# Four weight blocks of the second modulation scale, moved in one weight stream

## The chip, the cores and the metric

The kernel runs on the 8 cores of one Trainium2 chip. Each core computes 64 of the 512 token rows. The cores don't exchange data; each reads all the weights from memory for itself. The metric is the device time of the slowest core, in microseconds. A profile is one execution, recorded on every core, and its page shows the slowest one.

## The reference, cut to what matters

```python
mod = silu(c) @ w_ada + b_ada                       # six vectors of 1024
shift1, scale1, gate1, shift2, scale2, gate2 = split(mod, 6)
xn   = rmsnorm(x, g_pre1) * (1 + scale1) + shift1
proj = xn @ w_in                                    # pool channels | latents | gate A | gate B
y_pool = multiscale_pool(...) @ w_pool_o            # "mixer A"
y_mla  = latent_attention(...) @ w_mla_o            # "mixer B"
merged = sigmoid(gate_a) * y_pool + sigmoid(gate_b) * y_mla
h   = x + gate1 * rmsnorm(merged @ w_out, g_post1)
xn2 = rmsnorm(h, g_pre2) * (1 + scale2) + shift2    # scale2: the four blocks of this case
q   = xn2 @ w_query                                 # 8 heads, product keys
# top 16 of 128x128 experts a head; each pick gathers one row of expert_u and expert_v
y   = sum over the 128 picks of a token: gate * gelu(xn2 . u) * v
out = h + gate2 * rmsnorm(y, g_post2)
```

## The kernel before, in words

**The stream.** All large weights come through one ring of 8 buffers, 1 MB each (`ring`). SyncE (SP) issues one transfer for each of the 50 entries of the list `STREAM`, in its order (L341). From the ninth on it first waits until the block 8 places earlier was used: `s_ada` for an "A" block, `s_wused` for a "W" block. "A" blocks are parts of `w_ada`; VectorE (DVE) takes them in `ada_block(i)` (L603): two multiply-adds of 128x1024 elements for a block of the row-wise vectors. "W" blocks are taken by TensorE (PE) through `weights(b)`, in number order.

Counting from 0, the stream has at its places 24 and 25 the last two gate blocks (W8, W9); at 26 to 29 the blocks A16 to A19 of scale2; at 30, 31 `w_pool_o` (W10, W11, called `W_PO`); at 32, 33 `w_mla_o` (`W_MO`); at 34 to 37 `w_out` (W14 to W17, `W_OUT`); at 38 to 45 `w_query` (W18 to W25); at 46 to 49 the blocks A20 to A23 of gate2. One transfer that is not in the ring, the 1 MB of keys (`key_sb`), is issued by SP right behind block `W_QUERY - 1`, that is W17, and lies in the same queue.

**Modulation rows.** When the four blocks of a vector are summed over rows of partitions, `ada_sum_rows(n)` on PE adds the partitions up with a matrix of ones (two matmuls of 128x512, and two more that spread a gain vector, where the vector has one), and `ada_rows(vec)` on DVE copies the gain out of PSUM and combines it (two operations of 128x512; for shift2 one). n = 2 is scale2. The order of all instructions of an engine is written out by hand; semaphores tie the engines.

**Around the change.** PE: second half of gate B, sums for shift2, `W_PO` matmuls, sums for scale2, `W_MO` matmuls, transposes of the merged rows, `W_OUT` in two halves of two blocks, folds of squares, transposes of `xn2`, `w_query` in four pairs. DVE: blocks A15 to A19 with the gate1 and shift2 rows between, the products of mixers and gates (L756, L759, L761), `xn2` and `h` of the output projection (L584, L773), `xn2` of the second norm (L584, L777), then `route(0)`, which picks the first 16 experts of each token.

**Experts.** GpSimd (POOL) issues the expert gathers, 1 MB each, 61 whole ones and 6 halves (L407, L417), into 8 buffers `raw`. The first waits for `route(0)`; from the ninth on each waits until PE has added the slot 8 places earlier. For each slot DVE makes the dot products (L851), ScalarE (ACT) the weight (L553, L557, L561), PE the sum (L874). The last slot is followed by the final norm and the store.

Of the kernel before, what the change touches and what calls it, by code (L numbers as in the profile page):

```python
# [38 lines left out]
W_GATE = W_POOL + KH  # L39
W_PO = W_GATE + 2 * 2 * KH  # L40
W_MO = W_PO + 2
W_OUT = W_MO + 2
W_QUERY = W_OUT + 2 * KH
# [4 lines left out]
SHIFT1, SCALE1, GATE1, SHIFT2, SCALE2, GATE2 = range(6)  # L48
# [2 lines left out]
N_A = KH * len(CHUNKS) + 4 * len(ROW_VECS)  # L51
A_ROWS = KH * 4
A_LAST = N_A - 2 * KH

STREAM = [("A", i) for i in range(A_ROWS)] + [("W", 0), ("W", 1)]
X_AFTER = (("A", 0), ("A", 3))
# [3 lines left out]
STREAM += [("W", W_GATE + 2), ("W", W_GATE + 3), ("A", A_ROWS + 5), ("W", W_GATE + 4), ("W", W_GATE + 5)]  # L60
for _i in range(6, 8, 2):
    STREAM += [("A", A_ROWS + _i + _j) for _j in range(2)] + [("W", W_GATE + _i + _j) for _j in range(2)]
STREAM += [("A", i) for i in range(A_ROWS + W_PO - W_GATE, A_LAST)]
STREAM += [("W", i) for i in range(W_PO, W_QUERY)]
STREAM += [("W", i) for i in range(W_QUERY, N_W)]
STREAM += [("A", i) for i in range(A_LAST, N_A)]
PLACE = {block: j for j, block in enumerate(STREAM)}
# [25 lines left out]
LATE_ADA = (6, 9, 12, 15)  # L93
assert len(LATE_ADA) == N_A - A_LAST
NWD = 4

def build(nc, xa_in, cg_in, b_ada, wstream, lat_w, tab_in, k_upT, row_in, keys, expert_uv, out):
    base = (nc.sbuf_base + 31) // 32 * 32
    ctx = ExitStack()  # L100
    with ctx:
        def sem(name):
            return ctx.enter_context(nc.semaphore(name))
# [132 lines left out]
        s_mod = sem("mod_rows")  # L236
# [86 lines left out]
        def ring_ready(kind, b):  # L323
            j = PLACE[kind, b]
            return s_ring[j % RING], 16 * (j // RING + 1)

        def ring_slot(kind, b):
            return PLACE[kind, b] % RING

        def multiplied(b):  # L330

            return s_wused, b + 1
# [240 lines left out]
        def _(dve):  # L573
# [3 lines left out]
            def link(ins):  # L577

                count[0] += 1
                ins.then_inc(s_chain, 1)  # L580
                dve.wait_ge(s_chain, count[0])
# [7 lines left out]
            def ada_block(i):  # L589

                dve.wait_ge(*ring_ready("A", i))
                place = ring[:, ring_slot("A", i), :, :]
                if i < A_ROWS:
                    q, kh = divmod(i, KH)
                    vec, half = CHUNKS[q]
                    m = mod[:, vec, halves[half]]
                    terms = [(place[:, k, :], 4 * kh + k) for k in range(4)]
                else:
                    q, part = divmod(i - A_ROWS, 4)
                    m = mod[:, ROW_VECS[q], :]  # L600
                    terms = [(place[:, 2 * k:2 * k + 2, :].rearrange("p k n -> p (k n)"), 2 * part + k) for k in range(2)]
                for n, (rows_in, k) in enumerate(terms):
                    last = v.scalar_tensor_tensor(m, rows_in, csm[:, 2, k:k + 1], m, ALU.mult, ALU.add)  # L603
                    if n < len(terms) - 1:
                        link(last)
                last.then_inc(s_ada, 1)
                dve.wait_ge(s_ada, i + 1)
# [12 lines left out]
            def ada_rows(vec):  # L620

                n = (GATE1, SHIFT2, SCALE2, GATE2).index(vec)
                dve.wait_ge(s_adp, n + 1)
                m, s = mod[:, vec, 0:HALF], bank[ROWS_BANK[n]][:]
                if vec == SHIFT2:
                    last = v.tensor_copy(m, s)
                else:
                    link(v.tensor_copy(m, bank[GAIN_BANK[n]][:]))
                    last = v.scalar_tensor_tensor(m, s, 1.0 if vec == SCALE2 else 0.0, m, ALU.add, ALU.mult)
                last.then_inc(s_mod, 1)  # L630
# [115 lines left out]
            v.tensor_copy(oT[:], bank[6][:, 0:PAIRS * TOK].rearrange("p (k t) -> p k t", k=PAIRS)).then_inc(s_oT, 1)  # L746
            ada_rows(GATE1)
            ada_block(15)
            ada_block(16)
            ada_rows(SHIFT2)  # L750
            for i in range(17, A_LAST):
                ada_block(i)

            dve.wait_ge(*multiplied(W_PO + 1))
            dve.wait_ge(s_sg, 2)
            v.tensor_tensor(sg[:, 0, :], bank[2][:], sg[:, 0, :], ALU.mult).then_inc(s_ma, 1)  # L756
            ada_rows(SCALE2)
            dve.wait_ge(*multiplied(W_MO + 1))
            link(v.tensor_tensor(sg[:, 1, :], bank[3][:], sg[:, 1, :], ALU.mult))  # L759
            dve.wait_ge(s_ma, 1)  # L760
            v.tensor_tensor(sg[:, 0, :], sg[:, 0, :], sg[:, 1, :], ALU.add).then_inc(s_mg, 1)  # L761
            dve.wait_ge(s_mod, 2)

            def rstd_rows(col, n):
# [6 lines left out]
            link(scaled(xn2[:], bank[2][:], rstd_rows(SSZ, 5), mod[:, GATE1, 0:HALF]))  # L771
            dve.wait_ge(s_h0, 2)
            v.tensor_tensor(h[:], h[:], xn2[:], ALU.add).then_inc(s_h1, 1)  # L773
            dve.wait_ge(s_h1, 1)
            dve.wait_ge(s_mod, 3)
            link(scaled(xn2[:], h[:], rstd_rows(SSH, 6), mod[:, SCALE2, 0:HALF]))
# [71 lines left out]
            for n in range(SLOTS):  # L848
# [5 lines left out]
                if n in LATE_ADA:  # L854
                    ada_block(A_LAST + LATE_ADA.index(n))
                if n == LATE_ADA[-1] + 4:
# [15 lines left out]
        def _(pe):  # L872
            def matmul(o, l, r, first, last):
                return nc.tensor.matmul(o, l, r, start=bool(first), stop=bool(last))  # L874
# [33 lines left out]
            def ada_sum_rows(n):  # L908

                vec = (GATE1, SHIFT2, SCALE2, GATE2)[n]  # L910
                pe.wait_ge(s_ada, A_ROWS + 4 * (n + 1))
                if GAIN_BANK[n]:

                    pe.wait_ge(s_rows, 16)
                    for e in range(2):
                        matmul(bank[GAIN_BANK[n]][tiles[e], :], ones[0:1, 0:TOK], gains[:, GAINS.index(vec), halves[e]],
                               True, True)
                for e in range(2):
                    last = matmul(bank[ROWS_BANK[n]][tiles[e], :], ones[:, 0:TOK], mod[:, vec, halves[e]], True, True)
                last.then_inc(s_adp, 1)  # L920
# [52 lines left out]
            def packed(lhsT, b, o, k0, first, final):  # L973

                w = [weights(b), weights(b + 1)]
                for j in range(4):
                    for e in range(2):
                        last = matmul(o[tiles[e], :], lhsT(k0 + j), w[e][:, j, :], first and j == 0, final and j == 3)
                        if j == 3:
                            last.then_inc(s_wused, 1)  # L980
# [97 lines left out]

            packed(lambda k: ypT[:, k, :], W_PO, bank[2], 0, True, True)  # L1080
            pe.wait_ge(s_mod, 2)
            ada_sum_rows(2)
            pe.wait_ge(s_oT, 1)
            packed(lambda k: oT[:, k, :], W_MO, bank[3], 0, True, True)

            def turn(rows, o, n, signal):
                for k in range(n):
                    last = nc.tensor.transpose(o[:, k * P:(k + 1) * P], rows[:, k * P:(k + 1) * P], ident)  # L1088
                last.then_inc(signal, 1)
# [7 lines left out]
            def fold_squares(col, n):  # L1097
                pe.wait_ge(s_sq, n)
                matmul(bank[7][:, 0:1], fold, stat[:, col:col + 1], True, True).then_inc(s_ss, 1)

            fold_squares(SSZ, 1)
            fold_squares(SSH, 2)
            pe.wait_ge(s_xn2, 1)
            turn(xn2[:], bank[3], 4, s_xtr)

# [158 lines left out]
```

## Time and profile before

Median of 3 runs: 394.9 us (394.32 to 396.25). The profiled execution took 395.39 us; its slowest core's span is 393.0 us, and the other 2.4 us lie around the span.

| | busy us | share of span |
|---|---|---|
| PE | 246.5 | 63% |
| DVE | 217.3 | 55% |
| ACT | 105.9 | 27% |
| POOL | 86.0 | 22% |
| DMA queue of POOL (gathers), q0 | | 50.7% of 16 engines' span |
| DMA queue of SP, q1 | | 45.3% of 16 engines' span |

A number in square brackets behind an instruction is the time for which its engine had been idle, and what ended it. "issue" in a chain is time in which the engine waited for nothing that the profile shows.

### The profile page before, as it was taken

Reading aid. Unit: us, or ns where it says so; the run is one execution under the profiler, and the core shown is the slowest. Engines: PE = TensorE matmul, PEld = TensorE weight load, DVE = VectorE, ACT = ScalarE, POOL = GpSimd, SP = SyncE. Lnnn points to the kernel's source line nnn. Section 1 sums busy time; section 2 is a strip of 40 time slices with the busy share of each in tenths; the row PEclk is TensorE's granted clock in tenths of the full one; section 3 lists DMA queues with packets and bytes.
Section 4 is the critical chain, followed back from the end, with each engine's and each line's share of the span. In section 5 each row is a group of like instructions: output and inputs, shape, how many; then the busy total and the mean of one; then the engine's idle time right before and its main releaser. Section 6 shows DMA issues by size and latency. Waiting matters only on the chain.

```text
span 393.0 us, 3081 instructions; the slowest of 8 cores (390.2 to 393.0 us)
## 1 busy us (share of the span) xinstructions
PE 246.5 (63%) x969; PEld 95.9 (24%) x969; DVE 217.3 (55%) x438; ACT 105.9 (27%) x292; POOL 86.0 (22%) x92
## 2 busy tenths in 40 slices
PE   0528689999752973984427566574662555666963
PEld 0528585435210222442002001010100110000110
DVE  2779728878483213170398666973349733343352
ACT  1342203122300022232207222072220622222324
POOL 4024020000000000025114443136321253322500
PEclk9956688899985897799555855657555585555698
DMA  7999999999999999999999999999999999999991
GB/s 196 316 333 319 302 358 318 339 335 343 341 339 339 336 342 333 343 329 341 334 340 337 330 330 343 324 346 328 338 337 337 333 333 329 325 334 334 332 301 57
DMA packets 18133, 126.76 MB, mean 323 GB/s; under 512 B 2035, under 2 KB 2307, under 8 KB 3523
## 3 DMA queue, kind: packets, MB, share of 16 engines
q0 software_dynamic: 9648, 67.11, 50.7%
q1 hardware_dynamic: 8290, 59.30, 45.3%
q10 hardware_dynamic: 180, 0.16, 0.1%
q14 instruction: 8, 0.07, 0.1%
q8 instruction: 7, 0.11, 0.1%
HBM read 126.31 MB, written 0.26 MB: 322 GB/s over the span
## 4 chain that ended last, share of the span: by engine, by line
DMA 52%; PE 23%; DVE 13%; ACT 5%; issue 3%; POOL 2%; SPq 2%; POOLq 0%; DVEq 0%
DMA raw<-in_expert_uv,eidx 29%; PE bank L874 20%; DMA ring<-in_wstream 18%; DMA raw<-in_expert_uv,last_idx 5%; DVE mod L603 3%; DVE raw L851 2%; PE bank L924 2%; SPq L341 1%; POOL raw L407 1%; ACT wd L561 1%; POOL raw L417 1%; ACT L553 1%; ACT L539 1%; ACT wg L557 1%; DVE cand L819 1%
## 5 line engine op out<-in xcount | busy, mean ns | idle before, releaser
L874 PE MATMUL bank<-raw,wd 128*64 128x512 f32 x256 | 107.7, 953 | 87.1 <-ACT wd L561 84.3
L851 DVE SCALAR_TENSOR_TENSOR raw<-raw,xn2d 128x1024 f32<-128x1024 f32 x64 | 77.9, 1224 | 93.0 <-DMA raw<-in_expert_uv,eidx 89.8
L407 POOL DMA_INDIRECT raw<-in_expert_uv,eidx x61 | 65.4, 1072 | 236.9 <-DVE eidx L826 118.7
L603 DVE SCALAR_TENSOR_TENSOR mod<-ring,csm,mod 128x512 f32<-128x512 f32 (+1 forms) x64 | 66.0, 1031 | 10.8 <-DMA ring<-in_wstream 5.3
L874 PEld LDWEIGHTS bank<-raw,wd 128*64 128x64 f32 x256 | 19.2, 191 | 173.5 <-ACT wd L561 160.3
L553 ACT ACTIVATE gel<-actv 128x1 f32<-128x1 f32 x64 | 12.9, 201 | 136.3 <-DVE raw L851 136.3
L874 PE MATMUL bank<-ring,xw 128*64 128x512 f32 (+1 forms) x80 | 26.2, 695 | 1.2 <-DMA ring<-in_wstream 1.2
L561 ACT ACTIVATE wd<-keep,wg 128x64 f32<-128x64 f32 x64 | 22.2, 347 | 2.1
L557 ACT ACTIVATE wg<-gate,gel 128x1 f32<-128x1 f32 x64 | 18.8, 294 | 2.1
L874 PE MATMUL bank<-ring,xn2T 128*64 128x256 f32 x128 | 17.2, 430 | 0.7 <-ACT xn2T L521 0.7
L924 PE MATMUL bank<-latw,xa 128*128 128x160 f32 x64 | 13.4, 377 | 5.8 <-ACT xa L450 5.8
L874 PE MATMUL bank<-ring,ypT 128*64 128x512 f32 x16 | 6.5, 988 | 12.2 <-DMA ring<-in_wstream 12.2
L924 PEld LDWEIGHTS bank<-latw,xa 128*128 128x128 f32 x64 | 12.7, 256 | 6.0 <-issue 6.0
L874 PEld LDWEIGHTS bank<-ring,xw 128*64 128x64 f32 (+1 forms) x80 | 8.0, 163 | 17.3 <-issue 17.3
L874 PEld LDWEIGHTS bank<-ring,xn2T 128*64 128x64 f32 x128 | 10.2, 156 | 7.3 <-issue 3.0
L874 PE MATMUL bank<-ones,mod 128*128 128x1 f32 x32 | 5.8, 303 | 8.6 <-DVE mod L603 8.6
L382 POOL TENSOR_TENSOR sqx<-sqx 128x512 f32<-128x512 f32 x3 | 3.8, 1271 | 21.5 <-ACT sqx L440 21.2
L450 ACT ACTIVATE xa<-xa,mcol 128x512 f32<-128x512 f32 x8 | 5.1, 708 | 12.0 <-DVE mcol L615 12.0
L874 PE MATMUL bank<-ring,mT 128*64 128x512 f32 x32 | 7.3, 598 | 1.1 <-ACT mT L496 0.7
L782 DVE MAX8 top_v<-sc 128x8 f32<-128x128 f32 x8 | 1.9, 282 | 10.7 <-ACT sc L534 10.7
L496 ACT ACTIVATE mT<-bank 128x512 f32<-128x512 f32 x1 | 0.6, 597 | 26.6 <-PE bank L1088 26.6
L874 PEld LDWEIGHTS bank<-ones,mod 128*128 128x128 f32 x32 | 5.5, 259 | 9.1 <-DVE mod L603 9.1
(192 smaller groups left out, 264.6 us busy)
## 6 DMA issues: line engine op xcount, KB each, us to landing
ring<-in_wstream SPq DMA_DIRECT2D x50, 1024.0 KB, 18.9
latw<-in_lat_w SPq DMA_DIRECT2D x2, 832.0 KB, 26.5
tab<-in_tab SPq DMA_DIRECT2D x1, 1571.5 KB, 37.2
xa<-in_xa SPq DMA_DIRECT2D x1, 1536.0 KB, 21.1
key_sb<-in_keys SPq DMA_DIRECT2D x1, 1024.0 KB, 24.9
raw<-in_expert_uv,eidx POOLq DMA_INDIRECT x61, 20.5
xa<-in_xa SPq DMA_DIRECT2D x1, 512.0 KB, 10.2
wkT<-in_k_upT SPq DMA_DIRECT2D x1, 256.0 KB, 34.5
```

The source lines that it names most:

```text
L341: sp.dma_start(ring[:, j % RING, :, :], wstream[j, :, 0:BLOCK].rearrange("p (k n) -> p k n", k=4)).then_inc(s_ring[j % RING], 16)
L407: nc.gpsimd.indirect_dma_start(raw[:, n % NB].rearrange("p a d -> p (a d)"), None, expert_uv, index).then_inc(s_got[n % NB], 16)
L417: nc.gpsimd.indirect_dma_start(raw[:, n % NB, i, :], None, half_rows, index).then_inc(s_last[t][i], 16)
L450: a.activation(xa[:, :, k, :], xa[:, :, k, :], ACT.Copy, scale=mcol[:, 0, k:k + 1]).then_inc(s_xs, 1)
L539: a.activation(gexp[:, 1, :], gexp[:, 0, :], ACT.Exp).then_inc(s_ge, 1)
L553: a.activation(gel[:, col], actv[:, col], ACT.Gelu_apprx_tanh).then_inc(s_gelu, 1)
L557: a.activation(wg[:, col], gate[:, p % 2, k:k + 1], ACT.Copy, scale=gel[:, col]).then_inc(s_wg, 1)
L561: a.activation(wd[:, n % NWD, :], fold[:, 0:TOK], ACT.Copy, scale=wg[:, col]).then_inc(s_wd, 1)
L603: last = v.scalar_tensor_tensor(m, rows_in, csm[:, 2, k:k + 1], m, ALU.mult, ALU.add)
L851: v.scalar_tensor_tensor(raw[:, n % NB, 0, :], raw[:, n % NB, 0, :], 1.0, xn2d[:].rearrange("p e n -> p (e n)"), ALU.mult, ALU.mult, accum ...
L874: return nc.tensor.matmul(o, l, r, start=bool(first), stop=bool(last))
L924: return nc.tensor.matmul(o, l, r, start=bool(clears), stop=bool(last), skip_group_check=True)
```

## The change

The four blocks of scale2 leave their places ahead of the mixer projections. Two go in among the second half of `w_out`, two behind it. The instructions that use them, on DVE and on PE, move with them.

```diff
+A_SCALE = A_ROWS + 8
-STREAM += [("A", i) for i in range(A_ROWS + W_PO - W_GATE, A_LAST)]
-STREAM += [("W", i) for i in range(W_PO, W_QUERY)]
+STREAM += [("W", i) for i in range(W_PO, W_OUT + 2)]
+STREAM += [("A", A_SCALE), ("W", W_OUT + 2), ("A", A_SCALE + 1), ("W", W_OUT + 3), ("A", A_SCALE + 2), ("A", A_SCALE + 3)]
@@ DVE
             ada_block(15)
-            ada_block(16)
             ada_rows(SHIFT2)
-            for i in range(17, A_LAST):
-                ada_block(i)
...
             v.tensor_tensor(sg[:, 0, :], bank[2][:], sg[:, 0, :], ALU.mult).then_inc(s_ma, 1)
-            ada_rows(SCALE2)
             dve.wait_ge(*multiplied(W_MO + 1))
...
             v.tensor_tensor(sg[:, 0, :], sg[:, 0, :], sg[:, 1, :], ALU.add).then_inc(s_mg, 1)
+            ada_block(A_SCALE)
+            ada_block(A_SCALE + 1)
             dve.wait_ge(s_mod, 2)
...
             v.tensor_tensor(h[:], h[:], xn2[:], ALU.add).then_inc(s_h1, 1)
+            ada_block(A_SCALE + 2)
+            ada_block(A_SCALE + 3)
+            ada_rows(SCALE2)
             dve.wait_ge(s_h1, 1)
             dve.wait_ge(s_mod, 3)
@@ PE
             packed(lambda k: ypT[:, k, :], W_PO, bank[2], 0, True, True)
-            pe.wait_ge(s_mod, 2)
-            ada_sum_rows(2)
             pe.wait_ge(s_oT, 1)
...
             fold_squares(SSH, 2)
+            pe.wait_ge(s_mod, 2)
+            ada_sum_rows(2)
             pe.wait_ge(s_xn2, 1)
```

The places 26 to 37 become W10, W11, W12, W13, W14, W15, A16, W16, A17, W17, A18, A19. The keys are still issued right behind W17, so they now come ahead of A18. The places before 26 and from 38 on are as they were.

## Rows read from the trace of the kernel before

**Rows 1.** The page: shares of the chain of work that ended last, by engine.

```profile
DMA 52%; PE 23%; DVE 13%; ACT 5%; issue 3%; POOL 2%; SPq 2%; POOLq 0%; DVEq 0%
```

**Rows 2.** Stretches: length, busy us of PE, PEld, DVE, ACT, POOL, PEclk, DMA share, GB/s.

```profile
10.00:380.00 370.00, 240.46 (x948) 94.20 (x948) 209.66 (x426) 99.40 (x276) 81.16 (x81) 0.70 0.99 333
122.00:144.00 22.00, 16.27 (x60) 4.93 (x60) 3.46 (x5) 2.08 (x3) 0.00 (x0) 0.79 1.00 340
144.00:155.00 11.00, 5.00 (x22) 2.44 (x23) 3.21 (x6) 1.93 (x6) 0.00 (x0) 0.84 0.99 328
175.00:185.00 10.00, 5.65 (x52) 3.48 (x52) 0.00 (x0) 3.58 (x7) 7.11 (x8) 1.00 1.00 346
200.00:250.00 50.00, 30.06 (x72) 5.81 (x72) 38.51 (x82) 16.07 (x51) 17.52 (x16) 0.57 0.99 336
```

**Rows 3.** The chain that ended last, in order: start us, us, what.

```profile
90.81 15.98 DMA ring<-in_wstream
...
121.75 22.28 DMA ring<-in_wstream
```

**Rows 4.** Timeline of PE: start us, us, engine, line, operation, tiles, records [idle before].

```profile
106.92 5.35 PE L874 MATMUL bank<-ring,xw 128*64 128x512 f32 x16 [1.22 <-DMA ring<-in_wstream]
112.07 1.06 PE L874 MATMUL bank<-mod,ones 128*64 128x512 f32 x4
125.30 6.51 PE L874 MATMUL bank<-ring,ypT 128*64 128x512 f32 x16 [12.17 <-DMA ring<-in_wstream]
131.73 1.07 PE L874 MATMUL bank<-rows,ones 1*64 1x512 f32 x4
132.74 1.08 PE L874 MATMUL bank<-mod,ones 128*64 128x512 f32 x4
133.65 3.60 PE L874 MATMUL bank<-ring,oT 128*64 128x512 f32 x16
140.14 3.65 PE L874 MATMUL bank<-ring,mT 128*64 128x512 f32 x16 [0.69 <-ACT mT L496]
144.17 3.65 PE L874 MATMUL bank<-ring,mT 128*64 128x512 f32 x16 [0.37 <-DMA ring<-in_wstream]
156.42 6.31 PE L874 MATMUL bank<-ring,xn2T 128*64 128x256 f32 x32 [0.69 <-ACT xn2T L521]
165.78 3.67 PE L874 MATMUL bank<-ring,xn2T 128*64 128x256 f32 x32
193.59 1.97 PE L874 MATMUL bank<-raw,wd 128*64 128x512 f32 x4 [3.17 <-ACT wd L561]
```

**Rows 5.** Timeline of DVE, same columns.

```profile
105.75 0.69 DVE L628 COPY mod<-bank 128x512 f32<-128x512 f32 x1 [4.96 <-PE bank L874]
106.48 0.69 DVE L629 SCALAR_TENSOR_TENSOR mod<-bank,mod 128x512 f32<-128x512 f32 x1
...
113.84 7.88 DVE L603 SCALAR_TENSOR_TENSOR mod<-ring,csm,mod 128x1024 f32<-128x1024 f32 x6
...
150.37 0.69 DVE L773 TENSOR_TENSOR h<-h,xn 128x512 f32<-128x512 f32 x1
152.89 0.16 DVE L768 RECIPROCAL stat<-stat 128x1 f32<-128x1 f32 x1 [1.82 <-ACT stat L508]
...
153.87 0.69 DVE L777 TENSOR_TENSOR xn<-xn,mod 128x512 f32<-128x512 f32 x1
```

**Rows 6.** Timeline of POOL and DVE: the first gather's issue and its use.

```profile
174.41 1.14 POOL L407 DMA_INDIRECT raw<-in_expert_uv,eidx  x1 [118.67 <-DVE eidx L826]
...
186.21 1.23 DVE L851 SCALAR_TENSOR_TENSOR raw<-raw,xn2d 128x1024 f32<-128x1024 f32 x1 [11.54 <-DMA raw<-in_expert_uv,eidx]
```

**Rows 7.** DMA queues from 178.8 to 181.0 us; from 174.4 to 178.8 only q1 has any.

```profile
q1 hardware_dynamic: 56, 0.43, 56.5%
q0 software_dynamic: 37, 0.30, 45.4%
```

**Rows 8.** Issue to landing, gathers issued 188 to 385 us, then the one issued at 209.0.

```profile
DMA to landing us min/median/max: 12.6/20.3/22.2
...
DMA to landing us min/median/max: 13.4/13.4/13.4
```

## The prediction

> **What bounds the kernel now.** I read the shares of the chain first: 52% of what ended last is DMA, against 23% for PE and 13% for DVE [rows 1]. That alone can't tell whether the transfers are slow or late, so the stretches come next, with the DMA column in view. From 10 to 380 us the 16 DMA engines are busy for 0.99 of the time and move 333 GB/s. The stretches around the change, the start of the gathers and the middle of the experts show the same share, 0.99 to 1.00 at 328 to 346 GB/s, though PE, DVE and ACT are at work for very different parts of them [rows 2]. Third, the chain itself: the two long pieces ahead of the second norm are ring transfers of 15.98 and 22.28 us [rows 3]. In the timeline PE's first `W_PO` matmul stands idle for 12.17 us for its block, and the last `W_OUT` half starts 0.37 us behind the first, again released by a block [rows 4]. So PE is waiting for a queue that is never empty.
>
> The question that decides this case is whether that full queue paces the experts too, or the loop over 8 gather buffers does. Gathers take 20.3 us from issue to landing in the median. One that was issued at 209.0 us, behind a stall of slot releases by `route(1)`, took 13.4 us, and the rate of that stretch is 336 GB/s all the same [rows 2, 8]. A latency that falls when fewer transfers lie ahead, at an unchanged rate, is the mark of a queue that is limited by rate. 1 MB (1.049 MB in units of 10^6) at 336 GB/s is 3.1 us; 8 buffers at 3.1 us are 25 us, which is what a slot's round of 20.3 us in flight and some 4.7 us in use fills exactly. The kernel is thus bounded by its bytes over its rate, plus a head and a tail in which nothing streams. The change removes and adds no byte.
>
> **The change part by part.**
>
> *The ruler.* PE's waits give landing times. The block pair at places 24, 25 is there at 106.92, that at 30, 31 at 125.30, that at 36, 37 at 144.17 [rows 4]. Six places take 18.4 and 18.9 us, 3.06 and 3.14 us a block, 1 MB at some 340 GB/s. The places keep these times as long as the queue is fed; only their contents change.
>
> *What moves forward.* `W_PO` is complete at place 27 (113.0 us), `W_MO` at place 29 (119.2), the first half of `W_OUT` at 31 (125.3), each 12 us earlier, `W_OUT`'s last block at place 35 (137.9), 6.3 us earlier. A16 lands at 128.4 and A17 at 134.7. PE ends the shift2 sums at 112.07 + 1.06 = 113.1 [rows 4]. `W_PO` takes 3.6 to 6.5 us (both prices stand in rows 4: 3.60 for 16 records without a gap before, 6.51 behind a gap), `W_MO` likewise, so the mixers end between 122.8 and 125.7. From the end of `W_MO` at 137.25 to the first half of `W_OUT` at 140.14 there are 2.9 us; kept, they put this half between 125.7 and 128.6, done by 135 at the latest. All this lies ahead of W17. It costs nothing on the path, and gains nothing.
>
> *The second half of `W_OUT`* starts at 138.0. PE has then been idle for 3 us or more. Its price is 3.65 us with the clock up and 6.5 with it down: 141.7 to 144.5, against 147.82 before. From there to the end of `h` before were 3.24 us (147.82 to 150.37 + 0.69) [rows 4, 5]. `h` is ready at 144.9 to 147.7.
>
> *What moves back.* The keys, 1 MB, are issued behind W17 and so land at 141.0, A18 at 144.2 and A19 at 147.3. DVE takes A18 behind `h`, then A19, at 2.63 us each (7.88 us for six records is three blocks [rows 5]): 147.5 to 150.3 and 150.2 to 153.0. Here is a new wait: in front of the second norm DVE is held by A18 and A19, and queued behind them are the scale2 rows and `xn2`; PE waits with the transposes and ACT with `xn2T`. The sums on PE, two gain matmuls and two sums, were 1.07 + 1.08 = 2.15 us [rows 4] and hidden behind `W_PO`; now they are on the path. With the clock down four records of 128x512 cost 1.97 us, as the row at 193.59 shows, twice as much [rows 4], so 8 cost 3.94. That gives 152.4 to 157.0. DVE's two operations from 105.75 to 107.17 are 1.42 us [rows 5]: 153.9 to 158.5. The reciprocal, which waited for ACT before, now stands behind them, so all of 152.89 to 154.56 is paid, 1.67 us [rows 5]. `xn2` is ready at 155.5 to 160.1, against 154.56: 1.0 to 5.6 us later. The four blocks leave DVE's idle time at 113 to 122 us and two of them, the four sum matmuls and the two row operations enter the chain; that costs more than the 6.3 us by which W17 comes sooner.
>
> These prices hang on PE's clock. The same 16 records took 6.51 us behind 12.17 us of idleness and 3.65 us behind 0.37 [rows 4]. *TensorE: Matmul & The Clock Gate* of the Trainium skill, section Why this matters for your kernels, says that a DMA wait between bursts of matmuls lets the clock fall; by that rule the low prices apply to neither of my two bursts and `xn2` is near 160.1, and by the short prices it is near 155.5.
>
> I take 4 us later, nearer the slow end, because both bursts now stand behind a wait. The first query pair costs 6.31 us at the low clock and 3.67 at the high one [rows 4]; whether the sums just ahead of it leave the clock up I can't see, and 2.6 us could come back. So the first gather, issued at 174.41 before, is issued between 172.8 and 180.0, 178.4 as my value.
>
> *What this does to the end.* Nothing, as long as the queue doesn't run dry. Counting on from A19 at 147.3, the 12 blocks behind it keep the DMA engines busy until 185.0 us with no gather at all. Gather data first flows 4.4 us behind the issue: queue 0 has no packet before 178.8 [rows 6, 7]. So a gather may be issued as late as 180.6. My latest is 180.0. Each gather brings 3.1 us of data and POOL issues one in about 1.2 us, so after the first the queue fills. Later gathers mean that the gate2 blocks share the rate with fewer of them and land sooner; the bytes left at any moment are the same.
>
> *The ring's own feeding.* SP now waits for A16's use (130.7 or later) before query block 2, and for W16's and W17's (141.7 to 144.5) before blocks 3 and 5. At 144.5 the blocks of places 36 to 40 are in the queue or just landing, and these last until 156.7. For the two last query blocks it waits for A18 and A19, until 153.0, with three blocks (39 to 41, until 159.9 on the ruler) ahead. The gate2 blocks wait for the query blocks' use, at worst 5.6 us later than before; behind 166 us places 43 to 45 (to 172.4) are still in flight. Never fewer than two are left, so I cost it at nothing. If this cover were gone, each us without a transfer in flight would be a us at the end.
>
> Sum: 0 of bytes, 0 of gaps. Unknown, from both sides: the rate of a stretch varies between 328 and 346 GB/s [rows 2]. If 144 to 155 us went at 340, 11 x (1 - 328/340) = 0.4 us would be gained; a dry queue at the start of the gathers would cost 1 or 2. On the profiled execution that is 393.0 + 2.4 = 395.4 us, and on the median of the runs, 0.5 lower, 394.9; I say 395.0.
>
> **The rivals.**
>
> *A. The gather loop is paced by its 8 buffers, not by the rate (slower).* Then the start of the gathers counts in full: 394.9 + 4.0 = 398.9, between 393.3 and 400.5 by the bounds above. For it: the chain among the experts runs from buffer release to landing. Against it: 0.99 of share, and 13.4 us of latency at the same rate [rows 2, 8]. 0.08.
>
> *B. The queue runs dry ahead of the gathers (slower).* Place: between the last gate2 block and the first gather's data. It decides from an issue at 180.6 on, 6.2 us later than before, and costs one us for each us beyond. It needs both slow prices, and 0.6 us more or a faster stream. With an issue at 182.6 the time is 397. For it: my worst case is that near. Against: the low end is nearly 8 us away. 0.05.
>
> *C. The stream gets faster (faster).* The mixers release six ring slots 12 us sooner, and W-blocks and A-blocks alternate. If the stretch that the change touches, 107 to 190 us, went at the best rate shown, 346 instead of some 337 [rows 2], 83 x (1 - 337/346) = 2.2 us are gained: 392.7. Against it: the share there is 0.99 to 1.00 already. *HBM Reference* of the Trainium skill, section Specifications, puts a core's share of its memory at about 358 GB/s with both cores of a pair streaming, so by the page there is room above 340; at 358 those 83 us would shrink by an estimated 4.9 us. No stretch that I read reaches this. 0.12.
>
> **How the numbers follow.** No change has 0.75, A 0.08, B 0.05, C 0.12. A measurement of this kernel can tell about 0.5%, 2 us, from nothing. C makes 2 us or more in most of its cases: 0.10 faster. A gives some 0.07 slower, B 0.03, and 0.03 are left for a stall on some core that I don't see: 0.13 slower. The rest, 0.77, is within 0.5%. The range 393.2 to 397.4 holds the forecast with the scatter of the runs (394.32 to 396.25), most of B and the smaller half of C. It leaves out A.
>
> **What would show it.** Right: DMA share of 0.99 in every stretch from 10 to 380 us; PE's first `W_PO` matmul near 113 instead of 125.3 and the last `W_OUT` half near 138; a wait of DVE for ring blocks A18 or A19, or their work, between `h` and `xn2`; `xn2` later than 154.6; the last gather landing within a us or so of where it did. Wrong: the first gather moved and the end moved by the same (A); a stretch between 175 and 190 with a share under 0.95 (B); a clearly higher GB/s from 107 to 190 us (C). The step I trust least is how the clock prices the two bursts; it moves `xn2`, not the end.

## The result: slower by about half a per cent

The changed kernel took 397.57 us in the median of 20 runs (396.73 to 403.39), the kernel before 396.37 us in the median of 20 runs beside them. The ratio is 1.0048, with a 95% interval from 1.0027 to 1.0068: 1.1 to 2.7 us slower, 1.9 in the middle. The medians hold all runs; the ratio leaves out the slow ones, in which the cores of one die show a lower granted clock and a longer span. I had forecast no change, 395.0 us with a range from 393.2 to 397.4. The kernel before itself came out 1.5 us above the 394.9 that the forecast started from; the rest of the miss is the change. From the old start the same ratio would have given 396.8 us, inside the range, so that the time fell outside it is in part the start's doing. What counts against the forecast is the ratio: its middle lies just inside the half per cent that I had called no change, and its interval leaves out 1.

The profiled execution took 397.35 us (before: 395.39). Its slowest core is core 2, with a span of 395.6 us. The chain by engine, from the page of the kernel after, answers [rows 1]:

```profile
DMA 57%; PE 17%; DVE 13%; ACT 4%; issue 3%; POOL 2%; SPq 2%; POOLq 0%; DVEq 0%
```

The stretches of the same core, against [rows 2] (length, busy us of PE, PEld, DVE, ACT, POOL, PEclk, DMA share, GB/s):

```profile
10.00:380.00 370.00, 244.37 (x944) 95.10 (x942) 210.80 (x425) 98.17 (x275) 83.82 (x81) 0.68 0.99 330
122.00:144.00 22.00, 14.02 (x46) 4.20 (x42) 6.52 (x6) 2.29 (x4) 0.00 (x0) 0.71 0.99 337
...
175.00:185.00 10.00, 8.08 (x66) 4.70 (x64) 4.57 (x17) 3.81 (x8) 4.21 (x5) 0.81 0.95 288
200.00:250.00 50.00, 31.37 (x76) 5.97 (x74) 37.08 (x75) 16.09 (x51) 20.67 (x17) 0.56 0.99 333
```

Ahead of 144 us and behind 200 us the transfers run within 1% of before. Between 175 and 185 us they don't: 0.95 of share and 288 GB/s, where the kernel before had 1.00 and 346. Core 1 shows it finer (columns: length, PEclk, DMA share, GB/s):

```profile
165.00:170.00 5.00, 0.72 0.95 329
170.00:175.00 5.00, 0.81 0.91 261
175.00:180.00 5.00, 0.81 0.87 279
180.00:185.00 5.00, 0.81 0.85 251
185.00:190.00 5.00, 0.81 1.00 297
190.00:195.00 5.00, 0.53 1.01 324
```

The rate is already down at 170 us, some nine us ahead of the first gather (179.4 on this core), and it is not back at 185, where the DMA engines are all busy again. The clock of 0.81 on this core is not the reason: core 4, whose clock stood at 1.00 from 170 to 190 us, fares the same, with 292, 283 and 231 GB/s in the three stretches from 170 to 185 us.

What made the gathers late is in two timelines of core 2, PE first, against [rows 4]:

```profile
112.51 3.65 PE L876 MATMUL bank<-ring,ypT 128*64 128x512 f32 x16 [1.57 <-DMA ring<-in_wstream]
118.63 5.74 PE L876 MATMUL bank<-ring,oT 128*64 128x512 f32 x16 [2.47 <-DMA ring<-in_wstream]
...
137.27 6.47 PE L876 MATMUL bank<-ring,mT 128*64 128x512 f32 x16 [5.52 <-DMA ring<-in_wstream]
...
152.32 1.97 PE L876 MATMUL bank<-rows,ones 1*64 1x512 f32 x4 [3.86 <-issue]
154.22 1.98 PE L876 MATMUL bank<-mod,ones 128*64 128x512 f32 x4
...
161.36 6.39 PE L876 MATMUL bank<-ring,xn2T 128*64 128x256 f32 x32 [0.69 <-ACT xn2T L522]
```

and DVE, against [rows 5]:

```profile
146.37 0.69 DVE L772 TENSOR_TENSOR h<-h,xn 128x512 f32<-128x512 f32 x1
146.98 5.24 DVE L604 SCALAR_TENSOR_TENSOR mod<-ring,csm,mod 128x1024 f32<-128x1024 f32 x4
156.31 0.69 DVE L629 COPY mod<-bank 128x512 f32<-128x512 f32 x1 [4.09 <-PE bank L876]
...
158.81 0.69 DVE L779 TENSOR_TENSOR xn<-xn,mod 128x512 f32<-128x512 f32 x1
```

`h` is ready 4 us sooner than before. Then come 5.24 us of A18 and A19 on DVE, 3.9 us of sums on PE at the low clock (granted 0.50), and the two row operations; `xn2` is ready at 159.5. In the mean of the eight cores it is ready at 158.8 (before 154.1) and the first gather is issued at 178.5 (before 173.6).

In what follows the *loss* of a core is 40 us less the time that its bytes from 165 to 205 us would take at 335 GB/s, the rate of the kernel before. Its mean over the cores was -0.1 us before and 1.8 us after; the worst core lost 4.0. Of the 1.8 us, 1.1 were lost up to 185 us, nearly all of it on cores 1, 2, 4 and 7, and 0.7 behind it, where every core lost 0.3 to 0.9.

### The profile page after: what moved, and what is told of

Its sections match the earlier page's. It is cut to its first block, busy times and chain, and to the rows that moved or that the text cites. A ratio compares the mean times of both kernels' runs of the same rounds, so it can differ in the third digit from the quotient of the medians.

```text
span 395.6 us, 3081 instructions; the slowest of 8 cores (390.6 to 395.6 us)
## 1 busy us (share of the span) xinstructions
PE 252.5 (64%) x969; PEld 97.9 (25%) x969; DVE 219.0 (55%) x438; ACT 105.7 (27%) x292; POOL 88.7 (22%) x92
## 4 chain that ended last, share of the span: by engine, by line
DMA 57%; PE 17%; DVE 13%; ACT 4%; issue 3%; POOL 2%; SPq 2%; POOLq 0%; DVEq 0%
DMA raw<-in_expert_uv,eidx 27%; DMA ring<-in_wstream 26%; PE bank L876 16%; DMA raw<-in_expert_uv,last_idx 5%; DVE raw L853 3%; DVE mod L604 2%; POOL raw L408 1%; SPq L342 1%; ACT wd L562 1%; POOL raw L418 1%; ACT L554 1%; ACT L540 1%; ACT wg L558 1%; DVE cand L824 1%; DVE cand L821 1%
## 5 line engine op out<-in xcount | busy, mean ns | idle before, releaser
L408 POOL DMA_INDIRECT raw<-in_expert_uv,eidx x61 | 67.2, 1102 | 235.1 <-DVE eidx L828 123.6
L604 DVE SCALAR_TENSOR_TENSOR mod<-ring,csm,mod 128x512 f32<-128x512 f32 (+1 forms) x64 | 66.0, 1032 | 15.8 <-DMA ring<-in_wstream 10.6
L554 ACT ACTIVATE gel<-actv 128x1 f32<-128x1 f32 x64 | 12.8, 200 | 127.0 <-DVE raw L853 126.9
L876 PE MATMUL bank<-ring,xw 128*64 128x512 f32 (+1 forms) x80 | 24.7, 676 | 1.7 <-DMA ring<-in_wstream 1.7
L876 PE MATMUL bank<-ring,xn2T 128*64 128x256 f32 x128 | 19.6, 474 | 0.7 <-ACT xn2T L522 0.7
L876 PE MATMUL bank<-ring,mT 128*64 128x512 f32 x32 | 10.9, 845 | 6.2 <-DMA ring<-in_wstream 5.5
L876 PEld LDWEIGHTS bank<-ring,xn2T 128*64 128x64 f32 x128 | 11.1, 171 | 8.6 <-issue 3.2
L876 PE MATMUL bank<-rows,ones 1*64 1x512 f32 (+1 forms) x14 | 6.1, 883 | 3.9 <-issue 3.9
L388 POOL COPY shift_bc<-mcol 128x128 f32<-128x128 f32 x8 | 3.9, 530 | 18.9 <-DVE mcol L619 18.9
```

The costliest lines, as they stand in the source:

```text
L408: nc.gpsimd.indirect_dma_start(raw[:, n % NB].rearrange("p a d -> p (a d)"), None, expert_uv, index).then_inc(s_got[n % NB], 16)
L554: a.activation(gel[:, col], actv[:, col], ACT.Gelu_apprx_tanh).then_inc(s_gelu, 1)
```

## The experiments

Theory 1: the queue thins out. Late `xn2` makes the gate2 blocks and the gathers late, the engines run short of transfers around 170 to 185 us, and what they don't move there is missing at the end. Rival A: the loop over 8 gather buffers sets the pace, so that the gathers' start counts in full. Rival D: the new places of the blocks do the harm by themselves. All times below are means of eight cores in the profiled execution; each ratio is to runs of the kernel before made beside them. The last column comes from the timed runs: by how many us the span of the mean core, and that of the slowest core, exceeds the kernel before's.

| run | xn2 ready | first gather issued | last two ring blocks issued | mean loss, worst core | ratio (95%) | timed span above before, mean core, slowest core |
|---|---|---|---|---|---|---|
| before | 154.1 | 173.6 | 166.9, 168.6 | -0.1, 0.0 | | |
| after | 158.8 | 178.5 | 172.2, 174.1 | 1.8, 4.0 | 1.0048 (1.0027 to 1.0068) | 1.2, 1.8 |
| b_late_xn2 | 158.1 | 177.8 | 171.2, 172.9 | 0.7, 1.8 | 1.0035 (1.0013 to 1.0056) | 1.0, 1.4 |
| b_late_gather3 | 154.2 | 178.8 | 166.6, 168.3 | 1.6, 4.1 | 1.0092 (1.0061 to 1.0123) | 2.0, 3.6 |
| b_late_gather7 | 154.1 | 186.3 | 166.7, 168.4 | 9.2, 10.6 | 1.0307 (1.0271 to 1.0343) | 9.4, 10.5 |
| b_late_release | 154.9 | 174.4 | 177.2, 179.3 | 3.4, 7.3 | 1.0070 (1.0044 to 1.0097) | 2.0, 3.2 |
| a_a18_first | 157.7 | 177.2 | 170.7, 172.6 | 0.8, 1.1 | 1.0014 (0.9993 to 1.0036) | 0.6, 0.7 |
| a_keys_last | 152.4 | 171.9 | 165.5, 167.3 | 0.1, 0.8 | 1.0001 (0.9980 to 1.0023) | 0.0, 0.1 |
| a_warm | 157.0 | 176.4 | 170.0, 171.8 | 0.5, 1.4 | 1.0010 (0.9989 to 1.0031) | 0.6, 0.6 |
| b_warm | 154.5 | 172.7 | 166.0, 167.7 | -0.1, 0.1 | 1.0010 (0.9993 to 1.0028) | 0.2, 0.2 |
| b_late_gather1 (chip 2) | 152.9 | 173.9 | 165.4, 167.1 | -0.3, 0.0 | 1.0014 (0.9996 to 1.0033) | 0.3, 0.5 |
| b_late_gather2 (chip 2) | 153.0 | 176.2 | 165.8, 167.5 | -0.1, 0.6 | 1.0008 (0.9991 to 1.0024) | 0.3, 0.5 |
| b_late_release5 (chip 2) | 152.8 | 172.0 | 169.9, 171.6 | -0.4, 0.0 | 1.0047 (1.0018 to 1.0076) | 0.5, 1.7 |
| b_sp_late4 (chip 2) | 152.6 | 171.8 | 169.0, 169.4 | -0.3, 0.0 | 1.0020 (1.0005 to 1.0034) | 0.4, 0.7 |
| b_sp_late8 (chip 2) | 153.4 | 172.3 | 173.4, 173.8 | 2.0, 3.5 | 1.0081 (1.0049 to 1.0113) | 1.9, 3.1 |

The runs marked chip 2 were made where the kernel before took 391.6 to 391.7 us instead of 395.9 to 396.4, I take it on a faster chip; no profile of the kernel before was taken there, so these losses have no zero of their own and lie some 0.3 us low. For the change itself the last column is against the 392.5 us (mean core) and 394.3 us (slowest) that the kernel before showed beside the next runs.

**Late xn2 alone.** The stream is that of the kernel before.

```diff
             dve.wait_ge(s_h1, 1)
+            for _ in range(5):
+                link(v.memset(xn2d[:].rearrange("p e n -> p (e n)"), 0.0))
             dve.wait_ge(s_mod, 3)
```

> The kernel before, with five fills of 128x1024 on DVE (about 4.6 us) between h and the second norm; nothing else moved. In the profiles xn2 came 4.7 us later in the mean of the cores with the change (158.1 against 153.5). Theory 1, the queue thins out: xn2 late alone does the harm, because the gate2 blocks are issued late and the gathers start late, so DMA share falls below 0.97 between 170 and 185 us on several cores; about +1.9 us, 0.5%, the same as the change. Rival A, the gather loop is paced by its buffers: +4.6 us, share 0.99 throughout. Rival D, the harm lies in the new order of the stream or in where DVE and PE do the work: no change here, ratio 1.000.

Measured 1.0035, for a first gather 4.2 us late. Rival D is out as the cause of the whole: the old order of blocks with a late `xn2` is slower by an amount whose interval holds the change's. Rival A's 4.2 us (1.011) are out too. But the mean loss is 0.7 us where the change had 1.8, and it has its size only on some cores; core 3, the slowest, in the stretch from 165 to 185 us:

```profile
165.00:185.00 20.00, 0.94 0.97 313
```

**Late gathers alone**, with 1, 2, 3 and 7 fills.

```diff
+                if n == 0:
+                    for i in range(3):
+                        nc.gpsimd.memset(mod[:, 0:2, :], 0.0).then_inc(s_pad, 1)
+                        pool.wait_ge(s_pad, i + 1)
```

> The kernel before, with three fills of 128x2048 on POOL (about 5.5 us) ahead of the first gather; xn2 and the query pairs stay where they are, so the gate2 blocks are issued as before. Theory 1 in the form that the late issue of gate2 blocks matters: first gather data near 184, last ring block alone lands near 185; within 0.2% of before, at most +1 us. Theory 1 in the form that only the gathers' start matters: +1.5 to 2 us. Rival A: +5.5 us. Rival D: nothing.

> The kernel before, with seven fills of 128x2048 on POOL (about 12.5 us) ahead of the first gather, issued near 186. With the first dose of 5.3 us the ratio was 1.0092. Theory 1, a knee: the ring alone drains near 182 to 183, the loss is the time from there to the first gather's data (near 189) and a ramp: +8 to +10 us to before, and DMA share near 0 for some us between 183 and 189. Rival A, proportional from the first us: +12.5 us with share 0.99 wherever gathers run.

> The kernel before, with one fill of 128x2048 on POOL (1.8 us) ahead of the first gather, issued near 175.4 in the mean. Theory 1, a knee: the loss was 9.3 us in the profiled execution for a gather at 186.4, so it should start near 177; here at most 0.1%, ratio 0.999 to 1.001, no stretch under 0.97 of DMA share. Rival A: +1.8 us, 1.0045.

> The kernel before, with two fills of 128x2048 on POOL (3.6 us) ahead of the first gather, issued near 177.2. Theory 1: at the knee, ratio 1.000 to 1.003, a cores' mean of 0.3 to 0.8 us of transfer lost from 165 to 205 us. Rival A: +3.6 us, 1.009.

A gather that follows `xn2` 1.6 and 3.8 us later than before costs nothing that can be measured (1.0014 and 1.0008, where A wants 1.0045 and 1.009); 5.2 us cost more than I had allowed (1.0092, 2.4 to 4.9 us), and 12.8 us cost 9.3 us in the profiled executions (404.69 against 395.39) and 12.2 by the ratio. That is a knee, with nothing measurable in front of it, between 3.8 and 5.2 us. The ratio of the largest dose (10.7 to 13.6 us) would by itself fit Rival A's 12.5 and lies above the 8 to 10 that I expected; against A speak the queue, which stood empty where A wanted a share of 0.99, and the timed span of the mean core, 9.4 us longer and not 12.8. Core 0 of the run with two fills shows the flat part, first POOL's timeline, then the stretches from 165 us:

```profile
173.26 3.67 POOL L406 MEMSET mod<- 128x2048 f32 x2 [118.62 <-DVE eidx L831]
177.21 1.14 POOL L412 DMA_INDIRECT raw<-in_expert_uv,eidx  x1 [0.29 <-POOL mod L406]
```

```profile
165.00:185.00 20.00, 0.99 0.99 332
185.00:205.00 20.00, 0.50 0.99 339
```

and core 6 of the run with seven, whose gather is issued at 186.54, the queue as it ends:

```profile
177.50:180.00 2.50, 0.97 0.92 311
180.00:182.50 2.50, 0.81 0.37 144
182.50:185.00 2.50, 0.68 0.02 7
185.00:187.50 2.50, 0.50 0.00 0
187.50:190.00 2.50, 0.50 0.21 56
190.00:195.00 5.00, 0.50 1.00 274
```

The ring is dry near 182 on this core, not at 185, and its rate falls over the last 3 us. With the gathers the rate needs some us more to come up: 274 GB/s from 190 to 195 us, with all engines busy.

**Late issue of the last ring blocks alone.** First PE was loaded behind the first query pair, with ten and then with five matmuls; then SP was held by a wait, with no work added.

```diff
@@ PE, behind the first pair's scores
+                    for _ in range(10):
+                        matmul(bank[0][:], ones[:], xn2[:], True, True)
@@ SP, in another kernel
+                if j == len(STREAM) - 2:
+                    sp.wait_ge(s_scr, 2)      # b_sp_late8: s_qrow, 3
```

> The kernel before, with ten matmuls of 128x512 on PE (4.5 us at the high clock) behind the first query pair's scores: the first gather is issued as before, but query pairs 1 to 3 and so the issue of the last two gate2 blocks come 4.5 us later. Theory 1: the gathers, which start near 174, keep the engines supplied, so within 0.2% of before; the late issue costs only together with late gathers. If the late issue alone costs, +1 us or more and a share under 0.97 from 172 to 180. Rival A and D: nothing.

My price for the matmuls was half of the real one; ten took 8.85 us on core 3:

```profile
164.01 8.85 PE L874 MATMUL bank<-xn,ones 128*128 128x512 f32 x20
```

So the dose was double, and the expectation of no cost missed. On core 1 the queue was empty for some 5 us. Its first gather was late too, at 177.7, since `xn2` was late on this core, so it shows both kinds of lateness; cores 3, 4 and 5, with their gathers at 172.6, lost 1.2 to 1.6 us:

```profile
172.50:175.00 2.50, 0.81 0.81 305
175.00:177.50 2.50, 0.81 0.15 62
177.50:180.00 2.50, 0.81 0.00 0
180.00:182.50 2.50, 0.81 0.68 210
```

> The kernel before, with five matmuls of 128x512 on PE (4.4 us, by the 8.85 us that ten took) behind the first query pair's scores. The last two gate2 blocks are then issued near 172 and 174, as in the changed kernel (172.2 and 174.1 in the mean), with the first gather left near 173.6. If the late issue of these blocks costs by itself, the mean loss from 165 to 205 us is over 1 us and the ratio 1.003 or more; if it costs only as far as the queue holds less than one block before gather data flows, as I now hold, the ratio is 1.000 to 1.002 and the mean loss under 0.6 us.

> The kernel before, with SP waiting for the second query pair's scores ahead of the last two gate2 blocks; no engine does more work, and the first gather stays where it is. The two blocks are then issued near 171 and 172 instead of 167 and 169, as in the changed kernel or a little earlier. If the late issue costs by itself: 1.003 or more. If the queue still holds a block until gather data flows (1.2 MB and more at 172): 1.000 to 1.001, and then what the run with five matmuls lost in its timed executions has to do with PE and not with the queue.

> The same with the wait on the third pair's query rows: the last two gate2 blocks are issued near 174 to 175, 6 to 7 us later than before, when only A21 is left in the queue. My theory: the queue holds under 1 MB from 172 on, gather data flows from 176 to 178; a ramp is lost, 1 to 2 us in the cores' mean from 165 to 205 us, ratio 1.002 to 1.005. If only the start of the gathers counts: 1.000.

At 6 to 8 us (173.4 and 173.8 against 165.8 and 167.5 in b_late_gather2) the late issue costs by itself: 1.0081, more than the 1.002 to 1.005 that I expected, though the gathers start on time. Core 3 of that run:

```profile
170.00:172.50 2.50, 1.00 0.82 305
172.50:175.00 2.50, 1.00 0.65 180
```

At the smaller dose the timed runs say 1.0020 (with SP's wait) and 1.0047 (with five matmuls), with intervals that overlap from 1.0018 to 1.0034, while the profiled executions lost nothing. So a small cost is measured and not located. What holds is that both feeds count: the ring's last blocks and the gathers.

**The change, made less late.** Three kernels leave the blocks where the change puts them.

```diff
@@ a_a18_first, DVE
             ada_block(A_SCALE + 1)
+            ada_block(A_SCALE + 2)
             dve.wait_ge(s_mod, 2)
...
-            ada_block(A_SCALE + 2)
@@ a_keys_last: SP
-                if (kind, b) == ("W", W_QUERY - 1):
+                if (kind, b) == ("A", A_SCALE + 3):
@@ a_keys_last: blocks A_SCALE + 2 and + 3 ahead of the norm on DVE; on PE
+            pe.wait_ge(s_mod, 2)
+            ada_sum_rows(2)
             fold_squares(SSH, 2)
@@ a_warm, PE: five matmuls behind the first W_OUT half, three behind the second fold
+                    for _ in range(5):
+                        matmul(bank[0][:], ones[:], sg[:, 0, :], True, True)
```

> The changed kernel, with DVE taking A18 ahead of the output projection's norm, into its wait for the W17 product, instead of behind h. xn2 comes 2.6 us sooner than in the changed kernel, near 155.5 in the mean, and the first gather near 176. Theory 1: most of the loss is back, ratio to before 1.000 to 1.002, DMA share 0.98 or more from 170 to 185. Rival A: 2.6 us less than the changed kernel, about +2 us to before by its mean xn2. Rival D: as the changed kernel, 1.005.

It came out at 1.0014, as theory 1 wanted, but `xn2` gained only 1.1 us of the 2.6: with the keys ahead of it A18 lands too late to fit under the wait, and it now holds the norm up. Core 0:

```profile
144.21 2.60 DVE L604 SCALAR_TENSOR_TENSOR mod<-ring,csm,mod 128x1024 f32<-128x1024 f32 x2 [6.35 <-DMA ring<-in_wstream]
146.84 0.16 DVE L768 RECIPROCAL stat<-stat 128x1 f32<-128x1 f32 x1
```

> The changed kernel, repaired: the keys behind A19 instead of behind W17 (A18 and A19 land 3.1 us sooner), DVE takes A18 and A19 ahead of the output projection's norm, PE sums scale2 between the two folds. By the rows of the changed kernel xn2 is then ready near 154, as in the kernel before, though the four blocks stand where the change puts them. Theory 1, the harm is that the queue thins out because xn2 is late: ratio to before 0.999 to 1.002, bytes lost from 165 to 205 us under 0.5 us in the mean of the cores (changed kernel 1.8, before 0). Rival D, the place of the blocks does it: 1.005. Rival A, paced loop: as xn2 goes, about 1.000 too, so this run can't tell A.

1.0001. With `xn2` at 152.4, sooner than the 154 that I expected, the loss is gone, and so is the slowdown. On its core 2 A19 ends just ahead of the norm:

```profile
145.72 2.61 DVE L604 SCALAR_TENSOR_TENSOR mod<-ring,csm,mod 128x1024 f32<-128x1024 f32 x2 [0.77 <-DMA ring<-in_wstream]
148.36 0.16 DVE L769 RECIPROCAL stat<-stat 128x1 f32<-128x1 f32 x1
...
151.48 0.69 DVE L629 COPY mod<-bank 128x512 f32<-128x512 f32 x1 [1.45 <-PE bank L876]
```

> The changed kernel, with five plain matmuls of 128x512 on PE in its wait for W17 and three in its wait for A19, which read dead data and whose result nobody uses. If PE's clock prices the two bursts, the last W_OUT half takes 3.65 instead of 5.9 to 6.5 us and the scale2 sums 2.15 instead of 3.95: xn2 1.5 to 4 us sooner than 158.8. Theory 1: ratio to before 1.000 to 1.003. If the clock is not the cause of the slow bursts they stay at 6 and 3.95 us and the ratio stays at 1.005.

The bursts got shorter, and the ratio 1.0010. The first line is of core 5, the others are of core 3:

```profile
138.06 3.65 PE L876 MATMUL bank<-ring,mT 128*64 128x512 f32 x16 [0.62 <-DMA ring<-in_wstream]
...
137.72 4.43 PE L876 MATMUL bank<-ring,mT 128*64 128x512 f32 x16 [0.15 <-DMA ring<-in_wstream]
...
151.73 1.27 PE L876 MATMUL bank<-rows,ones 1*64 1x512 f32 x4
152.93 1.28 PE L876 MATMUL bank<-mod,ones 128*64 128x512 f32 x4
```

instead of 6.47 and 3.95 us. Core 5, with a granted clock of 1.00 in both bursts, is back at the prices of the high clock, 3.65 and 2.15. Core 3 was granted 0.81 in both, and 4.43 x 0.81 is 3.6: its work in the gaps gave back all that its clock allowed. This 0.81 is no mixture of two levels, as I had read every value between them: it stands unchanged in stretch after stretch, as from 170 to 190 us on core 1 of the changed kernel. On cores 0, 1, 4 and 6 the sums are back at 2.15 us as well, but the first burst only at 4.98 to 5.35.

**The kernel before, made earlier.**

```diff
             fold_squares(SSZ, 1)
+            for _ in range(2):
+                matmul(bank[0][:], ones[:], sg[:, 0, :], True, True)
             fold_squares(SSH, 2)
+            for _ in range(1):
+                matmul(bank[0][:], ones[:], sg[:, 0, :], True, True)
```

> The kernel before, with three plain matmuls of 128x512 on PE between the folds of the two norms, to keep its clock up to the first query pair (6.31 us at the low level, 3.67 at the high one). The first gather is then issued up to 3 us sooner than before, near 171. Theory 1: nothing is gained, ratio 0.998 to 1.001, since the queue was full already. Rival A, the gather loop is paced by its buffers: -2 to -3 us, 0.993 to 0.995.

The first gather came 0.9 us sooner, not 3, so this run has little to tell: 1.0010, nothing gained. A stronger case is a_keys_last, whose gathers start 1.6 us sooner than those of the kernel before and which is not faster either.

## Why the prediction was wrong

*What bounds the kernel: right.* Rival A fell at every dose below the knee. My sum for it had proved less: the 4.7 us in use that filled the round exactly are what 25 leaves over 20.3 and stand in no row. A single core shows it as well: with the change core 6's first gather was issued at 175.6 instead of 172.1, and its span went from 390.2 to 390.6 us only; it had lost 0.4 us of transfer. Over the 80 cores of the ten profiled executions that are not marked chip 2, a fit of the last gather's landing gives 0.87 us for each us of loss and 0.03 us for each us by which the first gather is later (0.76 and 0.01 without b_late_gather7).

*The forward half: right.* `W_PO` started at 112.5 (113.0 forecast), the last `W_OUT` half at 137.3 (138.0) and took 6.47 us (6.5). (A16's use comes to 131.0 by my own terms, not 130.7; nothing hangs on it.)

*The new wait: right in place and size.* I had `xn2` 4 us later and the first gather at 178.4, between 172.8 and 180.0; it was 4.7 us and 178.5, with cores from 175.6 to 179.6. That the two numbers for the gather meet so closely is luck: I had added 4.0 to core 0's 174.4, and the mean of the cores went up by 5.0 from 173.6. PE's clock priced both bursts as in [rows 4]: on core 2 it was granted at 0.55 in the last `W_OUT` half, 5.52 us of idleness behind the work before, and at 0.50 in the sums. This agrees with the rule that I had quoted from *TensorE: Matmul & The Clock Gate* of the Trainium skill, section Why this matters for your kernels. a_warm shows that work in the gaps takes most of it back.

*What this does to the end: wrong.* The step that failed is "Nothing, as long as the queue doesn't run dry", with its deadline of 180.6 us for the first gather. Issued at 178.5 in the mean and at 179.6 at the latest, ahead of that deadline, the gathers came with a loss of 1.8 us that I had put at 0. The sign that I had named for this, a stretch between 175 and 190 us with a share under 0.95, is there on core 1 (0.87 and 0.85). Three terms were off:

- The ruler ran too long. I counted 3.14 us a block to 185.0. With late gathers the last ring packets started at 183.5 us in the mean of the cores, and at 182.8 in b_late_gather7.
- I took the queue for full until it was empty. The runs show a fall of the rate before that: 261 GB/s from 170 to 175 us on core 1, with ring blocks still to come, 311 and then 144 GB/s at the end of b_late_gather7. I had written off the ring's feeding with "never fewer than two are left, so I cost it at nothing". That count stopped at 166 us. The four gate2 blocks were issued 5 us later than before, the last at 174.1, when by my own ruler only 1.5 blocks were left (until 178.7), and the queue of several cores held about one block at 172 us. That term alone costs when it is large (b_sp_late8).
- When the gathers take over late, the full rate doesn't come at once, and this part isn't seen in the share. It is 0.7 of the 1.8 us, and cores that had no gap have it too (core 5).

Against these, one term was too cautious: gather data flowed 2.4 us behind the issue in the mean, not 4.4, as the gathers found a short queue.

*The rivals.* B had the right place and the right cause, at a chance of 0.05, but its condition was wrong: it wanted an issue at 182.6 for a price of 2 us, and 1.9 us were lost with issues at 178.5, since the rate falls softly and ahead of the empty queue. My worst case stood 0.6 us from that condition; I should have read this as a likely cost, not as a margin. C, a faster stream, did not show: 337 GB/s from 122 to 144 us against 340.

The timed runs of the kernels with a gap are slower than their mean losses (b_late_gather3: 3.6 us by the ratio, 1.6 us of mean loss). The spans of the single cores explain most of this. The mean core's span grew by about the mean loss (2.0 us for b_late_gather3, 9.4 for 9.2 in b_late_gather7, 1.0 for 0.7 in b_late_xn2), and the slowest core's by more, 3.6, 10.5 and 1.4 us: the losses differ from core to core, and the metric takes the worst.

What is open: with the small doses of late issue the mean core is 0.4 to 0.5 us slower (b_sp_late4, b_late_release5), with an uncertainty of 0.3, and the profiles show no loss for it. How the 1.9 us of the change divide between late ring blocks and late gathers is not settled either.

## What to carry to other kernels

In a kernel that is bounded by its transfers, a change of order can't save bytes, only keep the queue fed or starve it; so look for the place where one stream of transfers ends and the next depends on computed values, and ask how long the first lasts there. Count the cover in what the first stream still has to move when the second is issued, not until the queue is empty. In the eleven profiles whose ring blocks were not held back, the 42 cores with 1.5 MB or more of the ring left at the first gather's issue lost nothing in the mean; the 19 with 1.0 to 1.5 MB lost 0.5 us, and the 19 with less than 1 MB but not none lost 1.7. So a margin of one block and a half is already the edge. Work that is moved behind a wait on DMA pays twice, with its own time and with the clock that the wait has let fall.

## What the runs showed that I had not expected

- A busy share of 0.99 or 1.00 doesn't mean the full rate. From 185 to 195 us core 5 moved 303 GB/s at a share of 0.99 with the change; the same stretch of the kernel before had 342 at 1.00. The rows of the kernel before and of the changed one:

```profile
185.00:195.00 10.00, 0.50 1.00 342
...
185.00:195.00 10.00, 0.74 0.99 303
```

- How long a gather takes to its first data depends on what is queued: 4.4 to 5.2 us from issue to the first packet on the cores of the kernel before, 1.8 to 3.3 us in b_sp_late8, where little stood ahead.
- The knee is steep. 3.8 us of delay cost nothing that can be measured and 5.2 us cost 0.9%, but in the two groups of runs whose kernels before differ by 1%; part of this step may be the chip.
